# Both output projections as three float32r products with 512 columns, the first half of the chunks panel by panel

**Trace summary.** The page is one execution under the profiler, slowest core; times in us unless marked ns, Lnnn a source line. Parts: engine busy times, 40 slices in busy tenths (PEclk is TensorE's granted clock), DMA queues, the critical chain, the costliest instruction groups (busy, mean ns, idle before and its releaser), DMA issues.

```text
span 3519.0 us, 37198 instructions
## 1 busy us (share of the span) xinstructions
PE 3144.4 (89%) x15893; PEld 2599.2 (74%) x15893; DVE 1410.3 (40%) x2146; ACT 820.8 (23%) x1071; POOL 833.9 (24%) x551
## 2 busy tenths in 40 slices
PE   8889865659899999997878989889999999999996
PEld 7768655558788888886866789866677787787784
DVE  4767265432333333336223434420104334334336
ACT  3221222210211111111236412221100322222230
POOL 0343233331211111113201145401102111111112
PEclk9999955559999999999988999999999999999998
DMA  4222211121111111111110110021020111111111
GB/s 132 53 54 77 70 36 49 31 70 68 60 48 48 48 48 48 48 48 36 64 42 25 37 43 19 13 90 54 24 108 23 38 48 48 37 47 48 48 48 72
DMA packets 156581, 180.54 MB, mean 51 GB/s; under 512 B 6320, under 2 KB 136048, under 8 KB 156416
## 3 DMA queue, kind: packets, MB, share of 16 engines
q1 hardware_dynamic: 147744, 166.51, 15.5%
q10 hardware_dynamic: 8672, 11.65, 0.9%
HBM read 158.05 MB, written 20.09 MB: 51 GB/s over the span
## 4 chain that ended last, share of the span: by engine, by line
PE 73%; DVE 10%; POOL 5%; issue 5%; ACT 3%; DMA 2%; SPq 0%; ACTq 0%; DVEq 0%; POOLq 0%
PE bank L127 72%; POOL f L158 5%; DVE f L158 4%; DVE f L166 2%; ACT f L147 2%; PE bank L142 1%; DVE f L175 1%; DVE f L163 1%; ACT r L150 1%; DMA f<-gr_s 1%; DMA f<-w_in 1%; ACT L147 1%; DVE r L158 1%; ACT f L150 0%; DMA f<-x 0%
## 5 line engine op out<-in xcount | busy, mean ns | idle before, releaser
L127 PE MATMUL bank<-r,r 128*128 128x512 f32 (+4 forms) x10824 | 2272.7, 371 | 78.5 <-DVE r L158 57.0
L127 PEld LDWEIGHTS bank<-r,r 128*128 128x128 f32 x10824 | 1880.7, 190 | 468.6 <-issue 67.1
L158 POOL TENSOR_TENSOR f<-f 128x512 f32<-128x512 f32 (+5 forms) x321 | 409.2, 1283 | 1929.7 <-ACT f L147 657.7
L158 DVE TENSOR_TENSOR f<-f,bank 128x512 f32<-128x512 f32 (+2 forms) x551 | 338.8, 638 | 462.6 <-PE bank L127 461.0
L127 PE MATMUL bank<-f 128*128 128x128 f32 (+8 forms) x2920 | 416.3, 345 | 114.3 <-DVE f L158 49.1
L127 PEld LDWEIGHTS bank<-f 128*128 128x128 f32 (+2 forms) x2920 | 359.6, 240 | 155.2 <-issue 85.7
L127 PE MATMUL bank<-f,f 128*128 128x256 f32 (+3 forms) x1556 | 412.9, 425 | 48.0 <-POOL f L158 37.5
L127 PEld LDWEIGHTS bank<-f,f 128*128 128x128 f32 (+1 forms) x1556 | 284.0, 192 | 149.6 <-issue 82.0
L158 DVE TENSOR_TENSOR r<-f,r 128x512 fp32r<-128x512 f32 (+3 forms) x137 | 186.2, 1359 | 516.7 <-ACT r L150 516.7
L166 DVE SCALAR_TENSOR_TENSOR f<-f,f 128x1024 f32<-128x1024 f32 (+2 forms) x150 | 192.7, 1285 | 391.9 <-ACT f L147 369.4
L150 ACT ACTIVATE r<-f 128x2048 fp32r<-128x2048 f32 (+3 forms) x185 | 246.5, 1352 | 405.9 <-DMA f<-w_up 182.1
(11 more groups left out here) (31 smaller groups left out, 626.8 us busy)
## 6 DMA issues: line engine op xcount, KB each, us to landing
f<-w_in SPq DMA_DIRECT2D x31, 1024.0 KB, 5.5
f<-w_up SPq DMA_DIRECT2D x44, 512.0 KB, 5.2
f<-w_mlp_in SPq DMA_DIRECT2D x16, 1024.0 KB, 5.3
f<-w_mlp_out SPq DMA_DIRECT2D x16, 1024.0 KB, 4.9
f<-w_down SPq DMA_DIRECT2D x11, 1024.0 KB, 5.0
f<-w_out SPq DMA_DIRECT2D x8, 1024.0 KB, 13.8
f<-x SPq DMA_DIRECT2D x4, 1024.0 KB, 12.0
f<-x SPq DMA_DIRECT2D x1, 4096.0 KB, 18.5
```

The source lines that it names most:

```text
L127: return self.g.matmul(out, lhs, rhs, start=start, stop=stop, skip_group_check=True)
L158: return self.g.tensor_tensor(out, a, b, op)
```

**Timings so far.**

| what | value |
|---|---|
| time, median of 3 runs | 3525.64 us |
| the profiled execution's own time / its span | 3520.78 / 3519.0 us |
| TensorE busy (matmul) | 3144.4 us, 89% |
| TensorE weight load busy | 2599.2 us, 74% |
| VectorE / ScalarE / GpSimd busy | 1410.3 / 820.8 / 833.9 us |
| granted TensorE clock, mean | 0.924 |
| chain that ended last: PE / DVE / POOL / issue / ACT / DMA | 73 / 10 / 5 / 5 / 3 / 2% |
| first projection: first and last product | 786.65 to 903.9 us |
| second projection: first and last product | 2601.32 to 2718.5 us |

**Task.**

```python
mixed = jnp.concatenate([y_a, y_b, y_c], axis=-1).astype(h.dtype) @ w_out[l]
h = layer_norm(ALPHA * h + mixed, ln1_g[l], ln1_b[l])
ff = jnp.square(jax.nn.relu(h @ w_mlp_in[l])) @ w_mlp_out[l]
h = layer_norm(ALPHA * h + ff, ln2_g[l], ln2_b[l])
```

**Modification.** Both projections get their weights as four panels of 4 blocks by 512 columns, with high and low parts, and the mixed activations are split into high and low parts too. In the first projection panels 0 and 1 are loaded, rounded and completed within the mixer stage. Chunks 0 to 3 keep four banks open and run panel by panel; chunks 4 to 7 run chunk by chunk. The turns are spread by a table (`turns`). The next stage's first panels are loaded at "half used" (the end of the first half of chunk 7) instead of at the end of the products.

```diff
         self.lnsm = [(sm.take(12), sm.take(2), sm.take(1)) for _ in range(2)]
+        self.o1 = out_panels(self, "w out", self.A["w_out"], [
+            (self.ring_at, self.ring_at + SLOT), (self.ring_at + 2 * SLOT, self.ring_at + 3 * SLOT),
+            (W.a + 8192, W.a + 8192 + SLOT), (M.a + 4096, M.a + 4096 + SLOT)])
         self.m = StageM(self)
         self.s = StageS(self)
...
 
-    def __init__(self, k, name, slots, items):
-        self.k, self.name, self.slots, self.items = k, name, slots, items
+    def __init__(self, k, name, slots, items, vector_only=False):
+        self.k, self.name, self.slots, self.items, self.vector_only = k, name, slots, items, vector_only
         self.size = [sum(s.shape[1] * s.shape[2] for _, s in it) for it in items]
 
...
-        if n >= len(self.items) or n % 2 != who:
+        if n >= len(self.items) or (who if self.vector_only else n % 2 != who):
             return
         g.wait_ge(*k.past(self.name, "high", n))
...
     fetch(0)
+    for n in range(2):
+        k.o1.load(g, n)
     fetch(1)
...
+        if i == 0:
+            for n in range(2):
+                k.o1.round(g, n)
...
+        if i == 0:
+            for n in range(2):
+                k.o1.rest(g, n, 0)
...
-def sp_out(k, g, tag, w, first, H, x, gain, off):
+
+
+def out_panels(k, name, w, slots):
     v = w.rearrange("(k p) n -> p k n", p=128)
-    for i in range(4):
-        if i == 2:
-            g.dma(H, x.rearrange("(c p) d -> p c d", p=128)).then_inc(*k.land(f"{tag} rows in", tag, "rows in"))
-            sp_ln(k, g, tag, gain, off)
-        dst = k.ring[(first + i) % 4].rearrange("p (k n) -> p k n", k=8)
-        g.dma(dst, v[:, :, 256 * i:256 * i + 256]).then_inc(*k.land(f"{tag} w in {i}", tag, "w in", i))
-
-
-def pe_out(k, g, tag, first, lhs, H):
-    ps = [k.ring[(first + i) % 4].rearrange("p (k n) -> p k n", k=8) for i in range(4)]
+    items = [[(0, v[:, 4 * i:4 * i + 4, 512 * n:512 * n + 512])] for n in range(2) for i in range(2)]
+    return Panels(k, name, slots, items, vector_only=True)
+
+
+def sp_rows(k, g, tag, H, x, h):
+    cs = slice(4 * h, 4 * h + 4)
+    g.dma(H[:, cs], x.rearrange("(c p) d -> p c d", p=128)[:, cs]).then_inc(*k.land(f"{tag} rows in {h}", tag, "rows in", h))
+
+
+def pe_out(k, g, tag, W, lhs, split, H):
+
+    def part(b, c, n, i):
+        cs = slice(128 * c, 128 * c + 128)
+        wh, wl = W.parts(2 * n + i, 4)
+        W.ready(g, 2 * n + i)
+        p = []
+        for e in range(4):
+            (lh, ll), rh, rl = lhs[4 * i + e], wh[:, e, :], wl[:, e, :]
+            p += [(lh[:, cs], rh), (lh[:, cs], rl), (ll[:, cs], rh)]
+        return g.sum(b, p, i == 0, i == 1)
+
+    def turn(c):
+        g.wait_ge(*k.past("ln", tag, c))
+        pe_turn(k, g, tag, H[:, c, :], c)
+
     for n in range(2):
-        for c in range(NC):
+        bb = []
+        for c in range(4):
             b, freed = k.take(tag, ALL, tag, "out", c, n)
             for f in freed:
                 g.wait_ge(*f)
-            for i in range(2):
-                g.wait_ge(*k.past(tag, "w in", 2 * n + i))
-                ins = g.sum(b[:, 256 * i:256 * i + 256],
-                            [(lhs[j][:, 128 * c:128 * c + 128], ps[2 * n + i][:, j, :]) for j in range(8)])
-            ins.then_inc(*k.up("rows out", tag, "product", c, n))
-            if n and c >= 2:
-                g.wait_ge(*k.past("ln", tag, c - 2))
-                pe_turn(k, g, tag, H[:, c - 2, :], c - 2)
+            bb.append(b)
+        for i in range(2):
+            for c in range(4):
+                g.wait_ge(*k.past(*split(c)))
+                ins = part(bb[c], c, n, i)
+                if i:
+                    ins.then_inc(*k.up("rows out", tag, "product", c, n))
+    for n in range(2):
+        for c in range(4, 8):
+            b, freed = k.take(tag, ALL, tag, "out", c, n)
+            for f in freed:
+                g.wait_ge(*f)
+            g.wait_ge(*k.past(*split(c)))
+            part(b, c, n, 0)
+            part(b, c, n, 1).then_inc(*k.up("rows out", tag, "product", c, n))
+            if c == 7:
+                k.also(tag, "half used" if n == 0 else "products")
+            for t in turns(c, n):
+                turn(t)
+
+
+def turns(c, n):
+
+    return {(5, 0): [0], (6, 0): [1], (7, 0): [2], (4, 1): [3], (6, 1): [4], (7, 1): [5]}.get((c, n), [])
+
+
+def act_out(k, g, tag, HT, chunks):
+    for c in chunks:
+        act_turn(k, g, tag, HT, c)
+
+
+def dve_out(k, g, tag, H, HT, between):
+
+    def add(c, n):
+        h = H[:, c, half_slice(n)]
+        g.wait_ge(*k.past(tag, "rows in", c // 4))
+        g.wait_ge(*k.past(tag, "product", c, n))
+        g.stt(h, h, ALPHA, k.bank(tag, "out", c, n), MUL, ADD).then_inc(*k.drain("rows added", tag, "out", c, n))
         if n:
-            k.also(tag, "products")
-
-
-def act_out(k, g, tag, HT):
-    for c in range(NC - 2):
-        act_turn(k, g, tag, HT, c)
-
-
-def dve_out(k, g, tag, H, HT):
-    g.wait_ge(*k.past(tag, "rows in"))
+            g.wait_ge(*k.past("drain", tag, "out", c, 1))
+            dve_ln(k, g, tag, c, H[:, c, :])
+
     for n in range(2):
-        for c in range(NC):
-            h = H[:, c, half_slice(n)]
-            g.wait_ge(*k.past(tag, "product", c, n))
-            g.stt(h, h, ALPHA, k.bank(tag, "out", c, n), MUL, ADD).then_inc(*k.drain("rows added", tag, "out", c, n))
-            if n:
-                g.wait_ge(*k.past("drain", tag, "out", c, 1))
-                dve_ln(k, g, tag, c, H[:, c, :])
-                if c >= 2:
-                    dve_turn(k, g, tag, HT, c - 2)
+        for c in range(4):
+            add(c, n)
+        if n == 0:
+            between()
+    for n in range(2):
+        for c in range(4, 8):
+            add(c, n)
+            for t in turns(c, n):
+                dve_turn(k, g, tag, HT, t)
 
...
-def mixed(k):
-    M = k.mix
-    mx = M.sb[:, M.a:M.b].rearrange("p (k t) -> p k t", k=8)
-    return [mx[:, j, :] for j in (2, 3, 4, 5, 6, 7, 0, 1)]
+
+MIXED = (2, 3, 4, 5, 6, 7, 0, 1)
+
+
+def mixed_chunk(k, c):
+    M, o = k.mix, (slice(None), slice(None), slice(128 * c, 128 * c + 128))
+    return k8(M.sb[:, M.a:M.b])[o], k.HT[0][o], k.HT[1][o]
 
 
 def sp_m(k, g):
     S = k.m
+    x, H, n = k.A["x"], k.H, k.late
     a_done(k, g)
-    n = k.late
+    k.o1.load(g, 2)
+    sp_rows(k, g, "o1", H, x, 0)
+    for c in range(NC):
+        g.wait_ge(*k.past("mixed low", c))
+    k.o1.load(g, 3)
+    sp_ln(k, g, "o1", "ln1_g", "ln1_b")
+    sp_rows(k, g, "o1", H, x, 1)
     g.dma(k.rows[:, n:], k.A["rows"][:, n:].to_broadcast([128, 1024])).then_inc(*k.land("late params in", "late params"))
-    sp_out(k, g, "o1", k.A["w_out"], 0, k.H, k.A["x"], "ln1_g", "ln1_b")
-    g.wait_ge(*k.past("o1", "products"))
+    g.wait_ge(*k.past("o1", "half used"))
     for n in range(len(S.panels.items)):
+        if n == 2:
+            g.wait_ge(*k.past("o1", "products"))
         if n == 3:
             for c in (6, 7):
                 g.wait_ge(*k.past("ln", "o1", c))
@@ -2005,7 +2068,7 @@
 def pe_m(k, g):
     S = k.m
     a_done(k, g)
-    pe_out(k, g, "o1", 0, mixed(k), k.H)
+    pe_out(k, g, "o1", k.o1, [(k.HT[0][:, j, :], k.HT[1][:, j, :]) for j in MIXED], lambda c: ("mixed low", c), k.H)
     xh, xl = k.HT
 
     def up(i, m, h):
@@ -2038,8 +2101,15 @@
 def act_m(k, g):
     S = k.m
     a_done(k, g)
-    act_out(k, g, "o1", k.HT)
+    for c in range(NC):
+        raw, hi, lo = mixed_chunk(k, c)
+        g.cp(hi, raw).then_inc(*k.up("mixed parts high", "mixed high", c))
+        if c == 3:
+            k.o1.round(g, 2)
+    k.o1.round(g, 3)
+    act_out(k, g, "o1", k.HT, range(3))
     S.panels.round(g, 0)
+    act_out(k, g, "o1", k.HT, range(3, 6))
     n = 0
     for i in range(16):
         S.panels.round(g, S.up[i] + 1)
@@ -2067,7 +2137,13 @@
 def dve_m(k, g):
     S = k.m
     a_done(k, g)
-    dve_out(k, g, "o1", k.H, k.HT)
+    for c in range(NC):
+        raw, hi, lo = mixed_chunk(k, c)
+        g.wait_ge(*k.past("mixed high", c))
+        g.tt(lo, raw, hi, SUB).then_inc(*k.up("mixed parts low", "mixed low", c))
+        if c == 3:
+            k.o1.rest(g, 2, 0)
+    dve_out(k, g, "o1", k.H, k.HT, lambda: k.o1.rest(g, 3, 0))
     S.panels.rest(g, 0, 0)
...
+
+
+        self.HT = tuple(k8(k.rb[:, at:at + 8192]) for at in (M.a, W.a))
+        at = W.b - 8192
+        self.o2 = out_panels(k, "w out 2", k.A["w_out_2"], slots + [(at, at + SLOT), (at + 2 * SLOT, at + 3 * SLOT)])
 
 
...
     g.wait_ge(*k.past("gates", "used", 6))
+    S.o2.load(g, 0)
+    sp_ln(k, g, "o2", "ln1_g_2", "ln1_b_2")
     g.wait_ge(*k.past("gates", "used", 7))
-    sp_out(k, g, "o2", A["w_out_2"], 2, S.H, k.xs, "ln1_g_2", "ln1_b_2")
+    for n in range(1, 4):
+        S.o2.load(g, n)
+    for h in range(2):
+        sp_rows(k, g, "o2", S.H, k.xs, h)
 
 
...
                         *k.up("gate products", "g", "branch", u, h, m))
-    for h in range(2):
-        for m in range(2):
```

(53 more changed lines are left out.)

**Forecast.** TensorE was taken to bound both projections. Gains 2 x 24.8 + 5 + 2 x 1.2, less 3 and 5, make 49; less panel waits 45.6, so 3525.6 becomes 3480 us, range 3466 to 3495.

**After the run.** Faster: a run takes 1.0% less time than it did.

The kernel after the change took 3489.36 us, the median of 4 runs (3487.24 to 3493.34), beside 3525.13 us for the kernel before (3520.53 to 3529.0, 4 runs). The ratio is 0.990, with a 95% interval of 0.9883 to 0.9918: 35.8 us less. The profiled execution has a span of 3485.9 us, 33.1 less than the one before.

What follows compares the result with a forecast made beforehand.

Steps and rivals of the forecast that it cites:

- a flat allowance of 3.4 us for waits between panels: At the weight panels' seams: a few microseconds taken off the summed gain of 49 us, leaving 45.6.
- 1.55 us saved per group, 24.8 per projection: Both projections: 24 float32r products at 0.232 us, 5.56 us a group instead of 7.11, over 16 groups each.
- The first product comes 5 us earlier relative to the mixers' end: First projection's start: splitting chunk 0, about 2.4 us, replaces the 8.31 us weight wait; TensorE starts some 5 us earlier.
- The mixers lose 5 us: Mixer stage: loading and rounding two panels, their low parts and the gate transfer queued behind 2 MB cost an estimated 5 us.
- 1 to 2 us back of each gap behind a projection: TensorE's idle 9.76 and 10.10 us behind the projections: next panel loads ahead, yet its low part waits for LayerNorm.
- A stall of 3 us at the second projection's panel seam: Second projection: VectorE forms panel 2's low part only after adding chunk 3, stalling TensorE about 3 us.
- The rival of the prediction: Products at 0.289 us save 6 us in all, mixers lose 10, seam 3: 3533 us; chance of slower 0.03.

**Why the prediction was right, and which of its terms were mis-sized.**

The prediction was 3480 us within 3466 to 3495; the kernel took 3489.36. The direction and the main mechanism were right, but the gap behind the first projection grew where it was to shrink. The terms of the sum were too favourable by some 16 us, and a flat allowance of 3.4 us for waits between panels took up only part of that.

**The main cause: each group of 512 columns costs fewer TensorE microseconds as three float32r products.** At full clock the 8 blocks by 512 columns of a chunk took 6.93 us as plain products and take 5.55 to 5.68 us now. With the three products replaced by one plain float32 product, and all the rest of the change kept, the kernel took 3524.45 us, the time before the change (3523.38 in the same session). So the whole gain of 35.8 us is the products' form, and the new order and the early loads together gain nothing. The width of 512 columns alone does little: such a group with its turn (the transposition of a normalized chunk) took 7.75 us as plain products of 512 columns, and 7.81 us before the change.

**The step that was mis-sized: 1.55 us saved per group, 24.8 per projection.** A group is one chunk's 512 output columns: 32 records of plain products before, 24 float32r products after. Its old price of 7.11 us was the average of the first 11 groups, 78.22 us, which begin at half clock behind the wait for weights. Its new price of 5.56 us came from a stretch of the MLP at full clock, so it left out that the new products begin at half clock too. The chain of the kernel before shows what a group costs at full clock:

```profile
865.75 6.93 PE bank L127 x32
872.68 0.87 PE bank L142 x8
873.55 6.93 PE bank L127 x32
```

and the chain of the kernel after:

```profile
854.95 5.68 PE bank L127 x24
...
861.50 5.58 PE bank L127 x24
...
879.91 5.57 PE bank L127 x24
```

So at full clock a group saves about 1.3 us, 21 per projection. TensorE's windows show the beginning, first in the kernel before (first product at 786.65), then in the changed kernel (at 788.51):

```profile
790.00:795.00 5.00, 5.00 (x24) 0.98 1.03 424
...
790.00:795.00 5.00, 5.00 (x15) 0.60 1.02 414
795.00:800.00 5.00, 5.00 (x22) 1.00 0.07 28
```

The figure behind the count is the granted clock. Before the change it was back at 0.98 by this window; after the change it was 0.60 there. Up to the first turn, 11 groups took 78.06 us before, 1.8 more than at 6.93 each, and 10 groups took 58.86 us after, some 3 more than at 5.6 each. With the five turns ahead of the last taken off (0.87 us each before, 0.79 after), a group of the first projection cost 7.05 us before and 5.80 after.

Measured from first product to last turn, the first projection fell by 20.3 us (117.10 to 96.80), 4.5 less than the 24.8 of the forecast. The second fell by 15.7 (117.04 to 101.34), and by 20.3 with the wait at its seam taken away (96.73). That makes 9 us for both; the price of the old form was about right over a whole projection, and the price of the new one was 0.24 us per group too low.

**The first product comes 5 us earlier relative to the mixers' end: right.** It is 4.21 us behind the mixers' last step, before it was 9.21.

**The mixers lose 5 us: right in kind, 6.6 measured.** Loading, rounding and completing two panels there delays a chain in which each engine waits for the one before it. With the panels fetched after the mixers instead, these got shorter by 8.3 us and the wait ahead of the first product longer by 6.7; the kernel took 3488.27 us, no different from 3489.36. In the first of the mixers' three rounds the loss was 4.8 us (the second round's scan came 127.26 us after the first transfer, 122.47 before the change). Issuing the panels' transfers behind the gate's brought 2 us of that back (125.26); the rest stayed with the work on the panels, 3.70 us on ScalarE and 4.50 us on VectorE. The size of the loss over the whole mixers is rough, as four kernels with the same mixers took 349.82 to 354.42 us.

**1 to 2 us back of each gap behind a projection: right for the second, wrong for the first.** The forecast was that VectorE's last LayerNorm and not the transfer would end the gap. Behind the second the stretch from the last turn to the next stage's first product fell by 1.7 us. Behind the first it grew by 2.8, because bringing the MLP's panels ahead let GpSimd form the second panel's low part while VectorE was in that LayerNorm: two passes took 6.72 us instead of 2.61. With GpSimd's work moved behind the first squaring they took 2.60 us and TensorE's gap was 8.41 us instead of 12.53 (9.76 before the change), so the forecast gain was there once the collision was gone. But the next wait grew by 2.5 us, and the kernel as a whole was not faster (3491.73 us). The forecast did not ask what GpSimd, off the chain, would collide with once it could start earlier.

**A stall of 3 us at the second projection's panel seam: right, but here it cost more than itself.** TensorE idled 3.07 us between panels 1 and 2, until VectorE had formed panel 2's low part. Forming that low part ahead of four additions removed the wait, shortened the projection by 4.6 us and brought the kernel to 3482.65 us, since the granted clock no longer fell (0.67 in the 5 us window behind the wait, 1.00 without it).

In sum, in the profiles: products 9 us less than forecast, gaps 3.5, mixers 1.6, seam 1.6; 49 forecast less these is 33, which is the difference of the spans.

The rival of the prediction, products at 0.289 us and a time of 3533, did not come about: 48 products behind each other took 11.34 us at full clock, 0.236 each. What it took for the price of frequent new stationary operands was the clock: in the first 5 us of the 48 products that it went by, the granted clock was 0.50. Its 3533 also left out the earlier start of 5 us and the 2.4 us of the gaps that the main sum has; with them it comes to about 3525.

The Trainium skill, page "FP8 and Floating Point Precision", section "TensorE Precision Notes", says that a true float32 product takes four passes through the array. The trace comes near that: 8 plain products of 512 columns took 6.88 us in the chain of the kernel with plain products, 0.86 each, beside 0.232 for a float32r product, 3.7 times as much.

**What to carry to other kernels.**

Where a float32 matmul bounds a stage, three float32r products are worth about a fifth of its time (6.93 to 5.6 us per 8 x 512 columns here), if the roundings fit beside it; compare prices only between stretches at the same granted clock. Loads and roundings "brought in ahead" must go into a stage with spare time on the engines of its chain; here they cost what they saved, in a stage whose engines wait for one another in turn. Look where a wait is left in the middle of dense matmuls, as its price can include a slow clock behind it, and check what the engines now free to run earlier will collide with.

**What the runs showed of the hardware.**

VectorE operations with two SBUF inputs and GpSimd's tensor operations did not share, they took turns. In the changed kernel's chain, behind the first projection:

```profile
888.61 1.29 DVE f L166
889.91 0.02 issue
889.93 5.40 DVE f L166
```

The first pass ran undisturbed; GpSimd's operation, issued at 888.91, ended at 894.25, which is 4.35 us behind the end of that pass (it takes 4.53 alone), and the second pass ended at 895.33, 1.08 behind GpSimd's end (it takes 1.28 alone). The same shows at the mixers' start, in the kernel before and in the one with the gate's transfer first: VectorE's scan took 4.00 us where GpSimd's product had started ahead of it, and 2.32 where it had not. A VectorE operation that reads a bank and one SBUF tile was not held up: the one at 883.58 in the changed kernel took 0.68 us beside GpSimd's operations of 883.14 to 887.22. The Trainium skill says so, page "SBUF — State Buffer", section "SBUF: two separate sides": the port pair common to both is locked for a whole instruction by whichever comes first, and the other waits. These traces agree.

That an idle time of 3.07 us within dense matmuls can be followed by a lower clock, and so cost 4.6 us, was not expected either. In the four kernels with float32r products and this wait, the granted clock in the 5 us behind it was 0.66 to 0.71; in the one with plain products, behind the same 3.07 us, it was 1.00. Why is open.
